# Dilated attention with the values as the stationary side and the weights scaled before their transposes

### What does this kernel compute?

```python
def dilated_group(q, k, v, bias, in_band, dilation):
    ...
    logits = jnp.einsum('bsnqhd,bsnkhd->bsnhqk', qs, kb) + bias
    ...
    m = jnp.max(logits, axis=-1, keepdims=True)
    p = jnp.exp(logits - m)
    s = jnp.sum(p, axis=-1, keepdims=True)
    o = jnp.einsum('bsnhqk,bsnkhd->bsnqhd', p, vb)
    o = o / jnp.transpose(s, (0, 1, 2, 4, 3, 5))
    lse = jnp.transpose((m + jnp.log(s))[..., 0], (0, 1, 2, 4, 3))
    ...

def dilated_attention_mixer(h, w_qkv, q_gain, k_gain, w_out, rel_bias):
    ...
    wts = jax.nn.softmax(jnp.stack(lses), axis=0)
    o = jnp.einsum('gbth,gbthd->bthd', wts, jnp.stack(outs))
    return o.reshape(B, T, N_HEADS_2 * HEAD_DIM).astype(h.dtype) @ w_out
```

### What does the change do?

The sum's inverse is no longer applied to the product with the values (`out`, into `OTB`): VectorE multiplies the exponentials in place with it, and the transposes of the weights wait for that (`b_scaled`). In the product with the values these become the stationary side and the transposed weights the moving one, so the result has features on partitions, two heads side by side, in one bank. The transposes of results (`turn_out`) fall away; the split for the projection reads the bank in reversed order of queries, and half of it moves to step 6 of the turn.

```diff
+        FIRST_OUT = TURN + 2
...
+        def out_bank(m):
+
+            return bank[7][:, 0:S].rearrange("p (t n) -> p t n", t=TT)[:, :, ::-1]
...
             def out_high(m):
-                act.wait_ge(sem("x_T"), m + 1)
-                act_f(OXH[:, m, :], bank[7][:, 0:S], ACT.Copy).then_inc(sem("ox_hi"), 1)
+                act.wait_ge(sem("b_pv"), 4 * m + 4)
+                act_f(in_blocks(OXH[:, m, :]), out_bank(m), ACT.Copy).then_inc(sem("ox_hi"), 1)
...
             def turn_keys(c, u):
                 U, b = c * NU + u, u % 2
-                pe.wait_ge(sem("b_exp"), U + 1)
+                pe.wait_ge(sem("b_scaled"), U + 1)
...
-                if U:
-                    pe.wait_ge(sem("b_out"), U)
+                m, h = c * TURN // 2 + x // 2, slice(64 * (x % 2), 64 * (x % 2) + 64)
+                if m >= 1:
+                    pe.wait_ge(sem("ox_lo"), m)
                 for j in range(N_GROUPS * nk):
                     g, kb = j // nk, j % nk
-                    last = nc.tensor.matmul(bank[7][:, 0:HD], ETX[b][:, j * P:(j + 1) * P],
-                                            VV[:, c % 2, 2 * g + kb, x * HD:(x + 1) * HD], start=j == 0,
-                                            stop=j == N_GROUPS * nk - 1)
+                    last = nc.tensor.matmul(bank[7][h, b * P:(b + 1) * P], VV[:, c % 2, 2 * g + kb, x * HD:(x + 1) * HD],
+                                            ETX[b][:, j * P:(j + 1) * P], start=j == 0, stop=j == N_GROUPS * nk - 1)
...
-            def turn_out(m):
-                pe.wait_ge(sem("b_out"), (m // 2 + 1) * NU)
-                if m:
-                    pe.wait_ge(sem("ox_lo"), m)
-                for tt in range(TT):
-                    last = nc.tensor.matmul(bank[7][:, tt * P:(tt + 1) * P], OTB[tt][:, m * P:(m + 1) * P], FLIP,
-                                            start=True, stop=True)
-                last.then_inc(sem("x_T"), 1)
...
             def invert(c, u):
+                b = u % 2
                 dve.wait_ge(sem("b_exp"), c * NU + u + 1)
-                if c * NU + u >= 2:
-                    dve.wait_ge(sem("b_out"), c * NU + u - 1)
-                vec.reciprocal(STAT[:, 4, u % 2:u % 2 + 1], STAT[:, 1, u % 2:u % 2 + 1]).then_inc(sem("b_recip"), 1)
-
-            def out(c, u):
-                U, x, b = c * NU + u, u // 2, u % 2
-                dve.wait_ge(sem("b_recip"), U + 1)
-                dve.wait_ge(sem("b_pv"), U + 1)
-                y = (c * TURN + x) * HD
-                TS(OTB[b][:, y:y + HD], bank[7][:, 0:HD], STAT[:, 4, b:b + 1], None, ALU.mult).then_inc(sem("b_out"), 1)
+                o.link(vec.reciprocal(STAT[:, 4, b:b + 1], STAT[:, 1, b:b + 1]))
+                e = ES[b][:, 0:N_GROUPS * (b + 1) * P]
+                TS(e, e, STAT[:, 4, b:b + 1], None, ALU.mult).then_inc(sem("b_scaled"), 1)
 
             def step(c, i):
+                if 1 <= i <= NU:
+                    invert(c, i - 1)
+                if i == FIRST_OUT:
+                    out_low(c * TURN // 2)
                 if i < NU:
                     peak(c, i)
-                if 1 <= i <= NU:
-                    invert(c, i - 1)
-                if i >= 2:
-                    out(c, i - 2)
```

More of the change, by code:

```diff
@@ L1677, in attention_mixer @@
         UB = [Region(ub0 + i * 3 * KB)(f"UB{i}", [N_GROUPS, S]) for i in range(4)]
-        OTB = [Region(spare0 + (5 + 4 * i) * KB)(f"OT{i}", [D]) for i in range(2)]
         qkv, ao = by_name["qkv"], by_name["attn_out"]
@@ L1686, in attention_mixer @@
         LAST_BEFORE = {(1, 0): 0, (1, 3): 1, (2, 0): 2, (2, 3): 3}
-        OUT_AT = {11: 0, 13: 1}
+        OUT_AT = {11: 1}
+        FIRST_OUT = TURN + 2
         def score_bank(n):
@@ L1693, in turn_bank, with in_blocks @@
             return PS[:, 5 * 512:5 * 512 + N_GROUPS * n]
+        def out_bank(m):
+            return bank[7][:, 0:S].rearrange("p (t n) -> p t n", t=TT)[:, :, ::-1]
+        def in_blocks(t):
+            return t.rearrange("p (t n) -> p t n", t=TT)
         def pool(pool):
@@ L1757, in step @@
             def step(c, i):
+                if i == FIRST_OUT:
+                    out_high(c * TURN // 2)
                 if i < NU:
@@ L1805, in act @@
                 step(TURNS - 1, i)
-            for m in (DC - 2, DC - 1):
-                out_high(m)
+            out_high(DC - 1)
             update.act(act)
@@ L1881, in behind @@
                     transposes(n)
-                c, w = s // TURN_TILES - 1, s % TURN_TILES
-                if 0 <= c < TURNS - 1 and w in OUT_AT:
-                    turn_out(2 * c + OUT_AT[w])
             def inside(t, k):
@@ L1900, in last_turn @@
                         step(TURNS - 1, i)
-                    for m in (DC - 2, DC - 1):
-                        turn_out(m)
             products(pe, qkv, HN, feed=norm.wait_chunk, after=behind, defer=OPENING, inside=inside)
@@ L1945, in invert @@
             def invert(c, u):
+                b = u % 2
                 dve.wait_ge(sem("b_exp"), c * NU + u + 1)
-                if c * NU + u >= 2:
-                    dve.wait_ge(sem("b_out"), c * NU + u - 1)
-                vec.reciprocal(STAT[:, 4, u % 2:u % 2 + 1], STAT[:, 1, u % 2:u % 2 + 1]).then_inc(sem("b_recip"), 1)
-            def out(c, u):
-                U, x, b = c * NU + u, u // 2, u % 2
-                dve.wait_ge(sem("b_recip"), U + 1)
-                dve.wait_ge(sem("b_pv"), U + 1)
-                y = (c * TURN + x) * HD
-                TS(OTB[b][:, y:y + HD], bank[7][:, 0:HD], STAT[:, 4, b:b + 1], None, ALU.mult).then_inc(sem("b_out"), 1)
+                o.link(vec.reciprocal(STAT[:, 4, b:b + 1], STAT[:, 1, b:b + 1]))
+                e = ES[b][:, 0:N_GROUPS * (b + 1) * P]
+                TS(e, e, STAT[:, 4, b:b + 1], None, ALU.mult).then_inc(sem("b_scaled"), 1)
             def step(c, i):
+                if 1 <= i <= NU:
+                    invert(c, i - 1)
+                if i == FIRST_OUT:
+                    out_low(c * TURN // 2)
                 if i < NU:
                     peak(c, i)
-                if 1 <= i <= NU:
-                    invert(c, i - 1)
-                if i >= 2:
-                    out(c, i - 2)
             def out_low(m):
                 dve.wait_ge(sem("ox_hi"), m + 1)
-                TTN(OXL[:, m, :], bank[7][:, 0:S], OXH[:, m, :].bitcast(f32), ALU.subtract).then_inc(sem("ox_lo"), 1)
+                TTN(in_blocks(OXL[:, m, :]), out_bank(m), in_blocks(OXH[:, m, :].bitcast(f32)), ALU.subtract).then_inc(sem("ox_lo"), 1)
             def before(s):
@@ L1998, in dve @@
                 step(TURNS - 1, i)
-            for m in (DC - 2, DC - 1):
-                out_low(m)
+            out_low(DC - 1)
             update.dve(dve)
```

### What did one profiled run look like?

How to read it: one execution, slowest core, us unless ns; L and a number is a source line. 1 busy time by engine, 2 the same in 40 slices (tenths; PEclk the granted TensorE clock), 3 DMA queues, 4 the chain that set the end, 5 groups by cost and what they waited for, 6 DMA issues and landing times.

```text
span 2620.0 us, 35695 instructions
## 1 busy us (share of the span) xinstructions
PE 2436.1 (93%) x13374; PEld 1676.6 (64%) x13375; DVE 1370.6 (52%) x2587; ACT 1002.0 (38%) x1789; POOL 77.9 (3%) x133
## 2 busy tenths in 40 slices
PE   6999969999999999999979999999999999987999
PEld 3767843443333433334358888888888878876888
DVE  5678732222232222222257778786785666654685
ACT  3644521111111111111145555654654656553553
POOL 0000010000000000000000000000001000000000
PEclk8999969999999999999989999999999999988999
DMA  8753369999999999999955554555555555541553
GB/s 312 252 196 129 102 262 417 417 416 416 418 417 417 417 416 417 417 417 417 417 195 184 180 186 163 177 188 182 184 179 177 187 114 133 141 109 42 168 187 119
DMA packets 310735, 673.69 MB, mean 257 GB/s; under 512 B 8484, under 2 KB 235983, under 8 KB 277728
## 3 DMA queue, kind: packets, MB, share of 16 engines
q1 hardware_dynamic: 307424, 663.66, 67.8%
q0 software_dynamic: 3200, 8.53, 2.2%
HBM read 670.51 MB, written 1.12 MB: 256 GB/s over the span
## 4 chain that ended last, share of the span: by engine, by line
PE 78%; DVE 12%; ACT 6%; issue 3%; DMA 1%; DVEq 0%; ACTq 0%; SPq 0%
PE PS L368 23%; PE PS L1282 17%; PE PS L369 11%; PE PS L1299 9%; PE PS L1270 5%; PE PS L376 5%; DVE WS L322 3%; PE PS L377 2%; ACT WS L318 2%; PE PS L1831 1%; PE PS L1854 1%; DVE LIN L1419 1%; DVE AC L1422 1%; DVE GLU L1415 1%; DVE XG L1411 1%
## 5 line engine op out<-in xcount | busy, mean ns | idle before, releaser
L368 PE MATMUL PS<-HN,WS 128*128 128x512 f32 x1952 | 711.6, 407 | 24.7 <-DVE WS L322 19.9
L322 DVE TENSOR_TENSOR WS<-RAW,WS 128x1024 fp32r<-128x1024 f32 (+1 forms) x452 | 539.6, 1205 | 163.1 <-ACT WS L318 157.4
L369 PE MATMUL PS<-HN,WS 128*128 128x256 f32 x1952 | 553.5, 284 | 0.0
L318 ACT ACTIVATE WS<-RAW 128x1024 fp32r<-128x1024 f32 (+1 forms) x452 | 462.3, 1036 | 86.5 <-PE PS L369 72.4
L1282 PE MATMUL PS<-W,XG 128*64 128x512 f32 x2048 | 448.7, 596 | 10.5 <-DVE XG L1411 10.5
L368 PEld LDWEIGHTS PS<-HN,WS 128*128 128x128 f32 x1952 | 372.7, 191 | 124.4 <-DVE WS L322 23.0
L369 PEld LDWEIGHTS PS<-HN,WS 128*128 128x128 f32 x1952 | 374.9, 192 | 0.3
L1282 PEld LDWEIGHTS PS<-W,XG 128*64 128x64 f32 x2048 | 149.6, 137 | 295.6 <-issue 295.6
L1415 DVE TENSOR_SCALAR GLU<-PS 128x512 f32<-128x512 f32 x32 | 22.1, 692 | 454.3 <-PE PS L1282 454.3
L368 PE MATMUL PS<-MI,WS 128*128 128x512 f32 x704 | 248.9, 399 | 0.0
L1299 PE MATMUL PS<-W,AT 128*64 128x512 f32 x1024 | 226.8, 595 | 22.0 <-ACT AT L1199 22.0
(11 more groups left out here) (342 smaller groups left out, 2636.5 us busy)
## 6 DMA issues: line engine op xcount, KB each, us to landing
W<-in_moe_w SPq DMA_DIRECT2D x192, 2048.0 KB, 14.7
RAW<-in_ffn_w_in SPq DMA_DIRECT2D x88, 1024.0 KB, 5.2
RAW<-in_attn_w_qkv SPq DMA_DIRECT2D x36, 1024.0 KB, 5.2
RAW<-in_ffn_w_out SPq DMA_DIRECT2D x32, 1024.0 KB, 5.0
RAW<-in_w_ada SPq DMA_DIRECT2D x24, 1024.0 KB, 7.8
RAW<-in_w_in SPq DMA_DIRECT2D x22, 1024.0 KB, 5.3
RAW<-in_ffn_w_out SPq DMA_DIRECT2D x16, 768.0 KB, 4.3
RAW<-in_conv_w_in SPq DMA_DIRECT2D x12, 1024.0 KB, 5.2
```

The costliest lines, as they stand in the source:

```text
L318: act_f(split_tile(0, n), raw_tile(n), ACT.Copy).then_inc(hi_done, 1)
L322: vec.tensor_tensor(split_tile(1, n), raw_tile(n), split_tile(0, n).bitcast(f32), ALU.subtract).then_inc(lo_done, 1)
L368: nc.tensor.matmul(both, hi[:, k, :], x2[:, :, kx, :], start=start, stop=False)
L369: ins = nc.tensor.matmul(half, lo[:, k, :], x2[:, 0, kx, :], start=False, stop=stop)
```

### What were the times without the change?

| what | us |
|---|---|
| time, median of 3 (lowest, highest) | 2612.14 (2606.21, 2613.46) |
| profiled execution: its time, its span | 2621.94, 2620.0 |
| TensorE products busy in the span | 2436.1 (93%) |
| VectorE busy | 1370.6 (52%) |
| ScalarE busy | 1002.0 (38%) |
| first turn inside the products, 2098 to 2146 us: TensorE, VectorE, ScalarE busy of 48.00 | 43.43, 27.53, 26.96 |
| behind it, 2146 to 2184 us: TensorE busy of 38.00 | 38.00 |
| last turn, 2360 to 2402 us: TensorE busy of 42.00 | 36.44 |

### What was predicted before the run?

TensorE was taken as the bound in the three turns inside the qkv products. About 11 us per turn, 33 for three, against some 2.4 gained in the last turn, gave +30 us: 2641 us, range 2618 to 2660.

### What happened to the run time?

New time over old: 1.0201, so slower.

The kernel after takes 2663.28 us (median of 4, 2661.43 to 2670.53) against 2609.35 us before beside it: 1.0201 of the time before, 95% interval 1.0175 to 1.0226, so slower by some 54 us. (The ratios here are worked out from the single runs and are not the exact quotients of the medians.) The profiled execution after has a span of 2668.2 us, that before 2620.0.

What follows compares the result with a forecast made beforehand.

Steps and rivals of the forecast that it cites:

- The step that failed: In the three turns inside the qkv products, waits were summed with no term for a lower TensorE clock behind them.
- smaller step: Product by the values: about the same length, 64 columns against a 128-column load becoming 128 moving columns against a 64-column load.
- the place in VectorE's order: Weight transposes wait for the scaling behind the addition and, in steps 3, 6 and 8, weight splits; about 11 us per turn.
- new waits: TensorE's waits at the weight transposes: 12.3 us plus about 4 per turn, of which waits already there absorb about 4.
- the steps 3, 6 and 8: Weight transposes behind a pair of weight splits could begin 2.5, 3.5 and 6.3 us later, 12.3 us per turn.
- steps 2, 4 and 7: Weight transposes behind an addition alone: some 1 to 1.6 us more each, about 4.
- waits that were there before: Waits already there, later in the turn, absorb about 4 us of the summed new waits.
- the gain: Result transposes dropped: about 1 us less per turn; the last turn gains some 2.4 us after the scaling's cost.
- The way to the other side: Splits run far ahead of a delayed TensorE, waits shrink to the scaling, hidden under score products; time about 2607 us.

### Why the prediction had the direction right and the size wrong

The prediction was 2641 us, slower by about 30; measured were 2663, slower by 54. The direction and the cause were right. The step that failed is that the sum let TensorE, the bounding engine, go on at full speed after each wait: the low clock behind the waits cost 22.7 us over three turns. A smaller step failed too: the product by the values was taken as equally long, and it holds TensorE about 2.4 us per turn longer.

**The main cause, shown.** The scaling of the attention weights stands between their exponential and their transposes. A turn makes the qkv products of four heads, and the attention of the heads before runs inside it as ten steps. VectorE works in program order and comes to the scaling only after its addition for a tile of products and, in three of the steps, after a 2.36 us pair of weight splits; TensorE waits for it. With the scaling left out the kernel took 2605.33 us (0.9971 of before); with the scaling moved ahead of the splits and nothing else changed it took 2612.49 us (1.0002); with the scaling alone put into the kernel before, one run took 2675.36 us. So what costs the 54 us is neither the new product nor the length of the pass (0.42 and 0.62 us), but the place in VectorE's order: directly as waits, and through the clock behind them.

**The waits: right in sum, in part by luck.** The prediction counted about 12 us of new waits per turn: 12.3 us in the steps 3, 6 and 8 that have splits ahead of the scaling, about 4 in steps 2, 4 and 7, and about 4 of that absorbed by waits that were there before. In the first turn TensorE's waits went from 4.4 to 17.0 us, 12.6 more. Steps 3 and 6 brought 2.25 and 3.10 us (forecast 2.5 and 3.5); step 8 waited 6.16 us, of which 1.74 had been there before, so 4.4 more (forecast 6.3); steps 2, 4 and 7 brought 3.9, and step 1 0.4. Of the other waits that were there before, 1.4 us fell away. The new waits and what they absorb were each put some 2.5 us too high, and the two errors cancel.

**The step that failed: the clock behind a wait.** The prediction let TensorE continue at full speed after each wait. In the trace a wait of 3.11 us is followed by 5.65 us of gapless work at a granted clock of 0.50, one of its two levels, 1.2 GHz; six passes of transposes take 1.54 us there instead of 0.87. The same TensorE work took 89.64, 88.30 and 81.94 us in the three turns, where it took 81.1, 82.2 and 73.9 with the waits filled by throwaway products that kept the clock at 0.98 to 1.00: 22.7 us that the sum did not have. With the fillings the whole kernel took 2638.61 us (1.0115 of before, where the change as made has 1.0201). The Trainium skill, page "TensorE: Matmul & The Clock Gate", section "HAM oscillation — how this bites in real kernels", describes a like pattern for a kernel that waits for DMA, where each burst of products starts at half rate behind its wait. The trace agrees, with 0.50 behind the wait of 3.11 us, but not for every wait: behind 2.25 us in step 3 the clock was 1.00. The trace of the kernel before held the sign already. Soon after the 1.74 us wait of step 8 in the first turn TensorE worked 3.40 us at 0.50:

```profile
2138.10:2141.50 3.40, 3.40 (x12) 2.67 (x10) 2.48 (x4) 3.39 (x6) 0.00 (x0) 0.50 0.47 40
```

**The smaller step that failed: the length of the product.** The prediction put the exchange of its two sides at nothing. At a granted clock of 1.00 the time from the first pass of a product to the first of the next tile went from 0.59 to 0.80 us for a unit of six passes, and from 1.26 to 1.45 for one of twelve; a unit is one head and one block of queries. A unit of twelve in step 3, before and then after:

```profile
2110.12 1.45 PE L1854 MATMUL PS<-VV,ETX 128*128 128x64 f32 x12
...
2111.38 0.48 PE L376 MATMUL PS<-WS,HN 128*128 128x512 f32 x1
```

```profile
2113.04 1.52 PE L1863 MATMUL PS<-ETX,VV 128*64 128x128 f32 x12
...
2114.49 0.50 PE L376 MATMUL PS<-WS,HN 128*128 128x512 f32 x1
```

The step from the transposes to the product took another 0.1 us longer. With eight units in a turn that is about 2.4 us, more than the 0.9 us that the transposes of results give back (two per turn at 0.45 us each). It fits the kernel with the scaling moved ahead of the splits, whose first turn was 2.4 us longer than before: 1.2 of waits and 2.4 of products less 0.9 make 2.7.

**The sum again.** The three turns grew by 20.7, 19.4 and 17.9 us, 58.0 in all: TensorE was idle 36 us longer and busy 22 us longer. The prediction had 33: some 12 us of waits a turn less 1 us of transposes. The busy part is the clock: with the waits filled, the same work was within 1.2 us per turn of what it took before (81.1, 82.2 and 73.9 against 81.4, 81.4 and 75.0), the other small terms cancelling. With 2.1 us gained in the last turn that is 56 between the two traces, against 54 between the medians. The whole spans of the traces differ by 48.2 only, since the traced execution after was 3.1 us quicker ahead of the first turn and 4.7 behind the last one; nothing on record shows why.

**What the change gives: small, and not separated from the clock.** The prediction put the gain at 1 us per turn and 2.4 us in the last turn, about 5.4 in all. The last turn went from 42.0 to 40.0 us at like clocks (0.74 and 0.77). The change without the scaling is faster by 0.29% (0.14 to 0.45%), some 8 us, but in its trace the three turns took 256.5 us against 256.6 before, and all of the gain lay in the last turn: 32.4 us at a clock of 0.99. How much of that is the change and how much the clock that the turn happened to get, these runs do not show. With the scaling ahead of the splits the three turns were 6.7 us longer than before and the last one 2.0 shorter. Of the waits in the first of these, 2.0 us are new: they are for the half of the results' split that now stands in step 6 behind the weight splits.

**The way to the other side: did not happen.** The prediction named as the way to no loss that the splits would run ahead of a delayed TensorE and the waits shrink to almost nothing. In the kernel a pair of splits needs the slots that the tile just finished has freed, so a delay of TensorE delays the splits too. The trace agrees: in step 8, TensorE came to its transposes 16.6 us later in the turn than before, and VectorE's splits started 14.8 us later.

### What carries over to other kernels?

Before putting a step of another engine between two operations of the bounding engine, look up where that engine stands in its program order at that moment: 0.4 to 0.6 us of work behind 2.4 us of something else brought waits of 2 to 6 us a time, and with the same work ahead of it the kernel took the time of before. When waits of the bounding TensorE are summed, add what the clock takes behind them: here it was 22.7 us beside 36 us of idle time in three turns. A quick test of that share is to fill the waits with throwaway products, which made this kernel some 22 us faster while it did more; compare stage by stage, since a stage without fillings ran at another clock too.

### What did the runs show of the hardware that was not expected?

- The clock fell also where no single wait was long. In step 2 of the first turn after, TensorE had waited 1.29 us in step 1, 0.36 us at its transposes and 1.41 us at those of step 2; the stretch behind them ran at a granted clock of 0.66:

```profile
2104.00:2109.00 5.00, 5.00 (x21) 3.94 (x20) 0.63 (x2) 2.24 (x5) 0.00 (x0) 0.66 0.14 16
```

- A wait alone did not settle the clock. Behind the 2.25 us wait of step 3 in the same turn, longer than any of those, it was 1.00:

```profile
2112.56:2117.60 5.04, 5.04 (x33) 4.16 (x33) 1.88 (x3) 1.88 (x4) 1.60 (x3) 1.00 0.96 250
```

- Exchanging the sides of the product by the values made it longer although the loads of its stationary side became shorter: 72 passes with 128 stationary and 64 moving columns took 8.99 us of TensorE and 8.67 us of loads, with 64 stationary and 128 moving 9.54 and 7.64, both in a first turn at a clock of 0.98.
- The last turn took very different times with the clock that it got, and not only by its own waits: with the same program for it, 39.98 us at 0.77 in the kernel after and 33.68 us at 1.00 in the one with filled waits, where TensorE waited 5.0 us in it instead of 3.2. Both came to it behind the same wait of 1.9 us; behind that the kernel after worked 19.83 us without a gap at 0.50 (2402.07 to 2421.90), the other one 3.80 us at a mean of 0.63. No run shows what made the difference.
